# Weight parts written over the landing slots, and a new order at the borders of the feed-forward stages

**Profile.** One profiled execution on the slowest core, in us unless ns is written; L12 is line 12 of the kernel. 1 busy time (PEld: TensorE's weight loads), 2 busy tenths in 40 slices (PEclk: granted clock), 3 DMA queues, 4 the chain that ended last, 5 costly groups with the idle time before them and its releaser, 6 DMA issues.

```text
span 2111.6 us, 26519 instructions
## 1 busy us (share of the span) xinstructions
PE 1975.9 (94%) x9594; PEld 1572.8 (74%) x9594; DVE 1072.6 (51%) x1891; ACT 871.8 (41%) x1734; POOL 173.3 (8%) x137
## 2 busy tenths in 40 slices
PE   7999999979999999899898689999999879989998
PEld 6788887878888887688888577888887655447773
DVE  4666666355344344467677554343446342035643
ACT  5665664253333225366575534233334220114430
POOL 0110110030000003001010040000004000001100
PEclk9999999999999999999999799999999979988999
DMA  5131124313232220413121122222231212110010
GB/s 186 41 100 60 41 80 156 123 61 120 80 118 81 96 103 20 120 42 79 40 80 41 60 88 93 80 103 96 81 118 45 86 53 100 64 40 1 0 40 40
DMA packets 116542, 161.31 MB, mean 76 GB/s; under 512 B 6021, under 2 KB 57059, under 8 KB 116451
## 3 DMA queue, kind: packets, MB, share of 16 engines
q1 hardware_dynamic: 115155, 155.38, 22.1%
q0 software_dynamic: 1296, 4.72, 0.6%
HBM read 157.98 MB, written 2.10 MB: 76 GB/s over the span
## 4 chain that ended last, share of the span: by engine, by line
PE 82%; DVE 9%; ACT 5%; issue 2%; DVEq 1%; ACTq 1%; DMA 0%; SPq 0%; POOLq 0%; POOL 0%
PE psum L885 42%; PE psum L660 8%; PE psum L986 7%; PE psum L1141 4%; PE psum L625 4%; PE psum L848 3%; PE psum L1222 2%; PE psum L1176 2%; PE psum L1018 2%; PE psum L1189 2%; PE psum L965 1%; PE psum L809 1%; DVE z_lo L1782 1%; DVE w_lo L1992 1%; ACT fT L1279 1%
## 5 line engine op out<-in xcount | busy, mean ns | idle before, releaser
L1992 DVE TENSOR_TENSOR w_lo<-slot,w_hi 128x512 fp32r<-128x512 f32 x304 | 214.0, 719 | 377.4 <-ACT w_hi L1448 377.4
L1448 ACT CAST w_hi<-slot 128x512 fp32r<-128x512 f32 x304 | 183.7, 620 | 446.9 <-PE psum L885 446.2
L885 PE MATMUL psum<-f_hi,w_hi 128*128 128x512 f32 (+1 forms) x576 | 214.4, 372 | 21.4 <-issue 8.5
L885 PE MATMUL psum<-f_lo,w_hi 128*128 128x512 f32 (+1 forms) x576 | 213.5, 371 | 0.0
L885 PE MATMUL psum<-f_hi,w_lo 128*128 128x512 f32 (+1 forms) x576 | 213.2, 370 | 0.0
L885 PE MATMUL psum<-w_hi,hid_hi 128*128 128x512 f32 x512 | 199.5, 390 | 0.0
L885 PE MATMUL psum<-w_hi,hid_lo 128*128 128x512 f32 x512 | 199.2, 389 | 0.0
L885 PE MATMUL psum<-w_lo,hid_hi 128*128 128x512 f32 x512 | 199.2, 389 | 0.0
L885 PEld LDWEIGHTS psum<-f_hi,w_hi 128*128 128x128 f32 x576 | 111.7, 194 | 40.2 <-issue 8.9
L625 PE MATMUL psum<-con,arena 128*128 128x128 f32 (+2 forms) x710 | 106.1, 288 | 23.4 <-ACT arena L1695 8.2
L885 PEld LDWEIGHTS psum<-f_hi,w_lo 128*128 128x128 f32 x576 | 111.7, 194 | 17.6
(11 more groups left out here) (309 smaller groups left out, 4118.9 us busy)
## 6 DMA issues: line engine op xcount, KB each, us to landing
slot<-in_w_mlp SPq DMA_DIRECT2D x128, 512.0 KB, 5.5
slot<-in_w_ssd SPq DMA_DIRECT2D x32, 512.0 KB, 5.6
slot<-in_w_hgrn SPq DMA_DIRECT2D x32, 512.0 KB, 6.6
slot<-in_w_ssd_out SPq DMA_DIRECT2D x16, 512.0 KB, 6.2
slot<-in_w_gate SPq DMA_DIRECT2D x16, 512.0 KB, 5.2
gb<-in_w_ssd SPq DMA_DIRECT2D x8, 512.0 KB, 8.3
slot<-in_w_hgrn_out SPq DMA_DIRECT2D x8, 512.0 KB, 5.3
slot<-in_w_mla SPq DMA_DIRECT2D x8, 512.0 KB, 5.5
```

Of the source, the lines that this page charges most:

```text
L885: m = pe.matmul(psum[:, bank[c], cols or slice(0, HALF)], a, m_, start=opens and k == 0 and n_pass == 0, stop=closes and k == KD - 1 and n ...
L1448: act.copy(w_hi[:, k, :], as_k(slot_of(stage, n))[:, k, :]).then_inc(high_made, 1)
L1992: dve.tensor_tensor(w_lo[:, k, :], as_k(slot_of(stage, n))[:, k, :], w_hi[:, k, :].bitcast(F32), ALU.subtract).then_inc(low_made, 1)
```

**Timings so far.**

- time, median of 3 runs: 2112.82 us (2112.81 to 2113.82)
- the profiled execution: 2113.44 us, span 2111.6 us
- TensorE matmul, busy: 1975.9 us (94%)
- VectorE, busy: 1072.6 us (51%)
- ScalarE, busy: 871.8 us (41%)
- GpSimd, busy: 173.3 us (8%)
- granted TensorE clock, mean: 0.967
- HBM read: 157.98 MB, 76 GB/s over the span
- share of L885 (the three-pass matmuls) in the chain that ended last: 42%

**Task.**

```python
# depth 0 mixes with ssd_mixer, depth 1 with hgrn2_mixer; each ends in a product with w_out
h = layer_norm(DEEPNORM_ALPHA * x + mix, ln_g[i, 0], ln_b[i, 0])
h = layer_norm(DEEPNORM_ALPHA * h + sq_relu_mlp(h, mlp_w1[i], mlp_w2[i]), ln_g[i, 1], ln_b[i, 1])
x = h + jax.nn.sigmoid(h @ ple_w_gate[i]) * (p[i] @ ple_w_proj[i])

def sq_relu_mlp(h, w1, w2):
    a = jax.nn.relu(h @ w1)
    return (a * a) @ w2
# then one attention layer (second_block) with the same x as input
```

**Change tried.** There are now two buffers for high parts, `w_his`, one for each slot; the low parts are written over the raw values in the slot itself (`w_los`). So a unit's high parts wait for the unit two before it instead of the one before it, and each quarter of a slot is given to its next transfer when TensorE has begun the block behind it, not when the low parts are made. At the borders: the split of the next stage's first weight unit moves from ahead of the last token tile to the tiles before it (ScalarE all at tile 0; VectorE in portions `MLP_SPLITS` and `GATE_SPLITS`, after each tile's norm); ScalarE writes the first half of a turned tile ahead of the next tile's square root; TensorE turns the last tile in the middle of the first half unit of the feed-forward (`halfway`) instead of after it; one PSUM bank order is changed. Some hunks that only pick the new buffers are left out.

```diff
@@ -73,6 +73,7 @@
...
 MLP_UNITS = ("up0", "up1", "down0", "down1")
+MLP_SPLITS, GATE_SPLITS = (2, 2, 1, 3), (3, 3, 2, 0)
...
@@ -245,7 +246,8 @@
...
         f_hi, f_lo = part("f_hi", 5632, KD, T), part("f_lo", 13824, KD, T)
-        w_hi, w_lo = part("w_hi", 17920, KD, HALF), part("w_lo", 22016, KD, HALF)
+        w_his = [part(f"w_hi{n}", 17920 + n * KD * HALF, KD, HALF) for n in range(2)]
+        w_los = [x_lo, z_lo]
         hid_hi, hid_lo = part("hid_hi", 0, KD, T), part("hid_lo", 9728, KD, T)
...
@@ -370,7 +372,7 @@
...
         banks.stage("ssd_out", [((0, t), b) for t, b in enumerate((1, 5, 6, 7))] + [(("yt", c), (4, 2, 3, 4)[c]) for c in range(NT)]
-                    + [((1, t), b) for t, b in enumerate((0, 2, 3, 1))])
+                    + [((1, t), b) for t, b in enumerate((0, 2, 1, 3))])
         norm_banks("norm00")
...
@@ -425,6 +427,11 @@
...
+        def parts_of(stage, n=0):
+            s = (unit0[stage] + n) % 2
+            return w_his[s], w_los[s]
         def as_k(s, cols=HALF):
...
@@ -466,10 +473,7 @@
...
                 u = unit0[stage] + n
-                if stage in in_parts and u - 2 in split_units:
-                    sp.wait_ge(low_made, (split_units.index(u - 2) + 1) * KD + i * (per * KD))
-                    sp.sem_inc(sig("slot_given"), 1)
-                elif stage == "hgrn_out" or stage == "hgrn" and per:
+                if stage == "hgrn_out" or stage == "hgrn" and per:
...
@@ -481,11 +485,17 @@
...
-                s, done = slot_free(stage, n, i, per)
+                u = unit0[stage] + n
+                by_piece = stage in in_parts and u - 2 in split_units
+                s, done = (slots[u % 2], units_landed[u % 2]) if by_piece else slot_free(stage, n, i, per)
                 nk = view[1]
...
                 for c in range(4):
+                    if by_piece:
+                        sp.wait_ge(blocks_begun, split_units.index(u - 2) * KD + ((c + 1) * step + 1) + i * (per * KD))
+                        sp.sem_inc(sig("slot_given"), 1)
                     sp.dma_start(dst[:, c * step:(c + 1) * step, :], w(c * step, step)).then_inc(done, 16)
...
@@ -865,7 +875,7 @@
...
             def times_parts(stage, n, operands, use, i=0, per=0, cs=range(4), begins=True, ends=True, ready=None,
-                            cols=None, opens=True, closes=True):
+                            cols=None, opens=True, closes=True, halfway=None):
...
@@ -877,6 +887,8 @@
...
                         ready(k)
+                    if halfway and k == KD // 2:
+                        halfway()
                     for c in cs:
...
@@ -894,6 +906,7 @@
...
                 h, part_ = n // 2, n % 2
+                w_hi, w_lo = parts_of("ssd_out", n)
                 times_parts("ssd_out", n, lambda t, k: (yT_hi[part_][:, k, t * P:(t + 1) * P], yT_lo[part_][:, k, t * P:(t + 1) * P],
...
@@ -924,8 +939,7 @@
...
                 input_ready(2)
-                up(0, 0, slice(0, T // 2), ends=False)
-                last_turn()
+                up(0, 0, slice(0, T // 2), ends=False, halfway=last_turn)
                 if i == 0:
...
@@ -1334,10 +1351,10 @@
...
                     landed(act, "ssd_out", n)
-                if n:
-                    act.wait_ge(blocks_begun, (n - 1) * KD + (k + 2))
+                if n >= 2:
+                    act.wait_ge(blocks_begun, (n - 2) * KD + (k + 2))
                 row = B_SN + (n % 2) * KD + k
-                act.mul(w_hi[:, k, :], as_k(slot_of("ssd_out", n))[:, k, :], col_b[:, row:row + 1]).then_inc(high_made, 1)
+                act.mul(parts_of("ssd_out", n)[0][:, k, :], as_k(slot_of("ssd_out", n))[:, k, :], col_b[:, row:row + 1]).then_inc(high_made, 1)
...
@@ -1444,8 +1461,8 @@
...
-                        act.wait_ge(blocks_begun, (u - 1) * KD + (k + 2) + i * (per * KD))
-                    act.copy(w_hi[:, k, :], as_k(slot_of(stage, n))[:, k, :]).then_inc(high_made, 1)
+                        act.wait_ge(blocks_begun, (u - 2) * KD + (k + 2) + i * (per * KD))
+                    act.copy(parts_of(stage, n)[0][:, k, :], as_k(slot_of(stage, n))[:, k, :]).then_inc(high_made, 1)
...
@@ -1454,25 +1471,23 @@
...
-            def norm(stage=None, gain=None, bias=None, parts=False, meanwhile=None, before_last=None):
+            def norm(stage=None, gain=None, bias=None, parts=False, split_next=None):
...
                 for t in range(NT + 1):
-                    if t == NT - 1 and before_last:
-                        before_last()
+                    if t > 0 and parts:
+                        turned_out(stage, t - 1, gain, bias)
                     if t < NT:
...
                     if t > 0 and stage:
-                        turned_out(stage, t - 1, gain, bias)
+                        turned_out(stage, t - 1, gain, bias, half=int(parts))
                         if parts:
-                            turned_out(stage, t - 1, gain, bias, half=1)
                             input_parts(stage, t - 1)
-                    if t == 1 and meanwhile:
-                        meanwhile()
+                    if t == 0 and split_next:
+                        split_next()
...
@@ -1510,7 +1525,7 @@
...
                 quarter(QUARTERS - 1, last=True)
-                norm(f"norm{i}1", B_G + 16 * i + 8, B_B + 16 * i + 8, parts=True, before_last=lambda: split_high(f"gate{i}"))
+                norm(f"norm{i}1", B_G + 16 * i + 8, B_B + 16 * i + 8, parts=True, split_next=lambda: split_high(f"gate{i}"))
...
@@ -1519,7 +1534,7 @@
...
-            norm("norm00", B_G, B_B, parts=True, before_last=lambda: split_high("mlp0"))
+            norm("norm00", B_G, B_B, parts=True, split_next=lambda: split_high("mlp0"))
             for i in range(DEPTH):
...
@@ -1644,8 +1659,8 @@
...
                 act.copy(o_hi[:, k, :], oT[:, k, :]).then_inc(sig("o_high"), 1)
-            split_high("hgrn_out", 1)
-            norm("norm10", B_G + 16, B_B + 16, parts=True, before_last=lambda: split_high("mlp1"))
+            split_high("hgrn_out", 1, follows=False)
+            norm("norm10", B_G + 16, B_B + 16, parts=True, split_next=lambda: split_high("mlp1"))
             mlp(1)
...
@@ -1984,10 +2000,11 @@
...
-            def split_low(stage, n=0, i=0, per=0):
+            def split_low(stage, n=0, i=0, per=0, ks=range(KD)):
                 first = (part0[stage] + n) * KD
-                for k in range(KD):
+                w_hi, w_lo = parts_of(stage, n)
+                for k in ks:
                     dve.wait_ge(high_made, first + (k + 1) + i * (per * KD))
...
@@ -1999,31 +2016,27 @@
...
-            def add_and_norm(add, meanwhile=None, before_last=None):
+            def add_and_norm(add, split_next, counts):
...
                         input_parts(t - 2)
-                        if before_last:
-                            before_last()
                     add(t)
...
                         input_parts(t - 2)
-                    if t == 1 and meanwhile:
-                        meanwhile()
+                    split_low(split_next, ks=range(sum(counts[:t]), sum(counts[:t + 1])))
                 input_parts(NT - 2)
...
-            def mixer_and_norm(out_stage, meanwhile=None, name=lambda h, t: (t, h),
-                               before_last=None, between=None):
+            def mixer_and_norm(out_stage, split_next, between=None):
                 def add(t, h=1):
-                    b = full(out_stage, *name(h, t))
+                    b = full(out_stage, (h, t))
                     cols = slice(h * HALF, (h + 1) * HALF)
...
@@ -2034,7 +2047,7 @@
...
                     between()
-                add_and_norm(add, meanwhile, before_last)
+                add_and_norm(add, split_next, MLP_SPLITS)
...
@@ -2080,8 +2093,7 @@
...
                     add(t, 0, q)
-                add_and_norm(lambda t: add(t, 1, q),
-                             before_last=lambda: split_low(f"gate{i}"))
+                add_and_norm(lambda t: add(t, 1, q), f"gate{i}", GATE_SPLITS)
...
@@ -2100,14 +2112,14 @@
...
-            mixer_and_norm("ssd_out", name=lambda h, t: ((h, t), 0), between=last_out_low,
-                           before_last=lambda: split_low("mlp0"))
+            mixer_and_norm("ssd_out", "mlp0", last_out_low)
             mlp(0)
...
                 cols = slice(c * P, (c + 1 + (c == 2)) * P)
+                w_hi, w_lo = w_his
                 dve.tensor_tensor(w_lo[:, :, cols], as_k(slot_of("hgrn", par))[:, :, cols], w_hi[:, :, cols].bitcast(F32),
...
```

More of the change, by code:

```diff
@@ L919, in down @@
                 def down(h, q, **results):
+                    w_hi, w_lo = parts_of(stage, 2 + h)
                     times_parts(stage, 2 + h, lambda t, k: (hid_hi[:, k, t * P:(t + 1) * P], hid_lo[:, k, t * P:(t + 1) * P],
@@ L947, in gate_results @@
                 def gate_results(h, **results):
+                    w_hi, w_lo = parts_of(f"gate{i}", h)
                     times_parts(f"gate{i}", h, lambda t, k: (f_hi[:, k, t * P:(t + 1) * P], f_lo[:, k, t * P:(t + 1) * P],
```

(6 more changed lines are left out.)

**Effect.** Change in run time: +0.58%.

The kernel after the change takes 2125.2 us (median of 4 runs, 2124.09 to 2126.55) against 2112.82 us before: ratio 1.0058, 95% interval 1.0041 to 1.0076. It is 12 us slower where 32 us less were forecast. The profiled execution has a span of 2123.2 us, 11.6 us more than before.

A forecast was written before the change was run, and what follows sets the result against it. TensorE was taken to bound the feed-forward stages, leaving gains only at four borders: about 10, 11 to 12, and twice 5 us, about 32 us in sum. Predicted 2081 us, range 2073 to 2094.

The forecast's parts named there:

- 32 us less: Whole kernel: about 10 us at the first feed-forward border, 11 to 12 at the second, 5 us at each gate.
- the four borders: Two feed-forward borders (first 432 to 461 us) and two gates (first 801 to 853 us): where TensorE's idle time can be won.
- the new buffers can give nothing: Feed-forward stages, 461 to 801 us: TensorE busy 340 of 340 us, each unit's split already hidden, so no gain there.
- some 18 of 28 us remain at the feed-forward border: First feed-forward border: 2 us turns and parts, 13 half unit, 1 last turn, 2 turning p; about 10 us less.
- the 5 us that come off at the gate: Gate, 801 to 853 us, 4 of 52 us idle, clock 0.93: weights split beforehand save 5 us, twice.
- the zero for the long runs: Long feed-forward runs: no change, since TensorE is already busy throughout at clock 1.00.
- 10, 11 to 12, and twice 5 us: Gains at the first feed-forward border, the second, and each of the two gates; sum about 32 us.
- The way to the other side: Strongest way to end slower: each of 32 feed-forward units waits 2 us, about 2145 us; slower given 0.03.
- late slots: Feed-forward units: a slot's last quarter is given only when the next unit begins; 5.5 us transfer and both splits follow.
- The 22 us that it gave a unit: Feed-forward unit length, from 327.33 us for 1488 matmuls, 96 in a unit; the late transfer and splits should fit.

**Why the prediction was wrong.**

**Main cause.** The change was to win at the four borders, where a unit's weights are split early, in VectorE's time between token tiles. It lost that gain because the new place of the splits is just behind the norm that releases GpSimd's residual multiply and add. While GpSimd runs, VectorE's subtraction of two operands in SBUF stands still: a split took 0.69 us alone and 2.9 us beside GpSimd, three of them 6.29 us instead of 1.89 us. With GpSimd's residual held until the last tile is normalized, and nothing else changed, the kernel took 2091.69 us instead of 2125.2 us, which is some 33 us. So with the collision moved away from the steps that TensorE waits for, the change is 1.2% faster than the kernel before (ratio 0.9884). Just as many splits, 22, are held up with it and without it; with it they lie where TensorE doesn't wait for them, or waits less.

**What bounds the stage, and the new buffers.** That TensorE bounds the feed-forward runs was right, and so was that the later release of the slots does no harm: no unit waits, and the transfers land in 3.6 us. But the forecast put these runs at no change ("the new buffers can give nothing") and missed that the buffers can take. Putting the low parts into the landing slots set three matmuls 693 to 699 ns apart instead of 680, which is 6.5 us in each 14 units, 13 us in the two runs. Moving the small buffers so that slots and arena lie a multiple of 2048 bytes apart brought 680 ns back in every unit, and the kernel to 2109.55 us. No row of the long run could have told this ahead; the mixer's output units of the kernel before could have, with 700 ns where they read `fT` and 680 ns where all they read lies in the arena.

**The terms of the sum.** The step that failed is that splits made early, beside the last token tiles, cost nothing there; on it rest both the estimate that some 18 of 28 us remain at the feed-forward border and the 5 us that come off at the gate. The second term that failed is the zero for the long runs, which lost 13 us. The forecast gains at the borders were 10, 11 to 12, and twice 5 us. The change gave 5.7 and 9.0 us, and lost 6.6 us at each gate. With GpSimd held the same four stretches fell by 9.7, 11.4, 6.0 and 6.0 us, 33 us against the 32 forecast. So the idle time at the borders was read rightly, and GpSimd was left out. That the four gains then come so near the forecast is in part chance: at the gates 4 us of idle time went and the granted clock rose from 0.94 to 1.00, at the feed-forward borders TensorE still waited 2.3 and 4.0 us for VectorE, and the slower spacing is in all four. What the turn in mid-unit and the other reorderings are worth by themselves was not separated. The warning stood in the kernel before: of the eight splits ahead of the last token tile at the first border, the first ran beside GpSimd's second operation and took 2.84 us, the next 0.68 us (start us, us, and what ran):

```profile
432.85 3.22 POOL L2457 TENSOR_TENSOR res<-res,gb 128x1024 f32<-128x1024 f32 x1
433.78 2.84 DVE L1992 TENSOR_TENSOR w_lo<-slot,w_hi 128x512 fp32r<-128x512 f32 x1
436.54 0.68 DVE L1992 TENSOR_TENSOR w_lo<-slot,w_hi 128x512 fp32r<-128x512 f32 x1
```

**The way to the other side.** The forecast named late slots as the strongest way to end slower, about 2145 us, and gave slower 3 chances in 100. That way didn't come; two others did, neither named. The 22 us that it gave a unit are 21.1 us by the numbers it was worked out from and 21.8 us by the starts of the units; nothing hangs on the difference.

**By the Trainium skill.** The Trainium skill's page SBUF — State Buffer says in its section "Who interferes with whom" that a VectorE instruction with two SBUF inputs contends with a GpSimd instruction that reads SBUF, and in "Summary: rules for kernel authors" that the second of them to issue blocks until the first is done. By that rule, each split that meets a residual operation waits for it; the trace agrees (2.9 us instead of 0.69 us a split, 2.7 us a residual operation), and so does the add from PSUM, which has one SBUF input: at the first feed-forward border it took 0.67 us beside a GpSimd operation (418.20 us, GpSimd from 417.81 to 420.56 us) and 0.69 us alone. The section "Who interferes with whom" also says that TensorE never waits on anyone; no other engine made it wait in the long runs here, yet its spacing changed with where its operands lie.

**What stays open.** Why such an offset widens the spacing, and which power of two is the condition: for slots and arena only 800 and 832 bytes more than a multiple of 2048, and none, were tried. A step of 512 bytes is harmless: the stationary operand is a slice of 128 columns that starts 0, 512, 1024 or 1536 bytes into its row, and in the kernel before three matmuls take 679 to 680 ns in all units behind the first of a run whichever slice it is. No run had both GpSimd held and the small buffers moved; by the two gains the two together would take some 2076 us, an estimate. Of the difference to the kernel before, the 2.0 us from the second gate to the end can be the clock, which in a stretch of 50 us there was 0.69 instead of 0.73, some 2 us by estimate; no run tests it.

**What to carry to other kernels.**

Before work is moved into an engine's gaps, look at what starts in the same gap on its neighbours: here the same norm released both VectorE's splits and GpSimd's residual, and a wait on one line of GpSimd's list was worth more than the whole change had lost. When a buffer gets a new home, compare the count of matmuls in a full stretch and not its busy time; keep the operands of one matmul stream at equal offsets, which here cost only the order of the allocations. And look at single operations beside the mean of a group: one slow split among seven quick ones was the sign that was missed.

**What the runs showed of the hardware that wasn't expected.**

A subtraction of two SBUF operands of 128x512 on VectorE took 0.69 us alone and 2.8 to 2.9 us beside GpSimd's multiply or add of 128x1024; in each of the gate's first three token tiles two such GpSimd operations, 2.7 to 3.3 us long, held up two of them.

The spacing of back-to-back float32r matmuls of 512 columns depends on the distance between the operands' buffers: 226.7 ns where slots, `fT` and arena differ by multiples of 2048 bytes; 231 to 233 ns on average where slots and arena differ by 800 bytes more; and with 832 bytes more, 229 ns where the slot's operand streams and 231 ns where it is the stationary one. All at a granted clock of 1.00, the higher level of 2.4 GHz. For the halves of 256 columns the sign was the other way: three took 360 ns at equal offsets and 354 ns after the change (medians).
